# Scores of two heads issued back to back in two attention stages

### Which function is being tuned?

```python
# for each head and each tile of 128 queries, float32
s = q @ k.T * dh ** -0.5 + bias          # masks are part of the bias
p = exp(s - max(s));  o = (p @ v) / sum(p)
```

### What does the change do?

In B and N the scores of items n and n+1 are issued one after the other in each even step n, and none in odd steps. Banks for both are waited for first. The score banks become four (0 to 3) instead of three in these two attentions. Transposes and value products stay in their steps, and A and all other engines' programs are as they were.

```diff
-def te_attention(K, name, items, q, k, nk, val, ready, during=None):
+def te_attention(K, name, items, q, k, nk, val, ready, during=None, ahead=0):
-    t, scores = K.t, Ring(0, 1, 2)
+    t, scores = K.t, Ring(0, 1, 2, 3) if ahead else Ring(0, 1, 2)
...
     for n in range(N + 4):
-        if n < N:
-            qt, h = items[n]
+        due = range(n, n + 1 + ahead) if n < N and not (ahead and n % 2) else ()
+        us = [te_bank(K, scores.next(), (name, "s", s)) for s in due]
+        for s, u in zip(due, us):
+            qt, h = items[s]
             w = nk(qt)
-            u = te_bank(K, scores.next(), (name, "s", n))
-            for mark in ready if n == 0 else ():
+            for mark in ready if s == 0 else ():
                 t.wait_ge(*mark)
             t.matmul(u.ps[:, 0:w], q(h, qt), k(h, w), start=True, stop=True).then_inc(K.full[u.b], 1)
...
-                 during={9: lambda: te_norm_turn(K, "a", 2, 512)})
+                 during={9: lambda: te_norm_turn(K, "a", 2, 512)}, ahead=1)
...
-                 lambda qt: 512, lambda h, j: K.nv[:, j, pair_of(h)], [K.taken_out(("nv", 3))])
+                 lambda qt: 512, lambda h, j: K.nv[:, j, pair_of(h)], [K.taken_out(("nv", 3))], ahead=1)
```

### What did one profiled run look like?

One profiled execution on the slowest core, in us unless ns is written; L12 is line 12 of the kernel. 1 busy time (PEld: TensorE's weight loads), 2 busy tenths in 40 slices (PEclk: granted clock), 3 DMA queues, 4 the chain that ended last, 5 costly groups with the idle time before them and its releaser, 6 DMA issues.

```text
span 1265.2 us, 14739 instructions
## 1 busy us (share of the span) xinstructions
PE 1060.2 (84%) x6042; PEld 848.5 (67%) x6042; DVE 557.7 (44%) x855; ACT 434.5 (34%) x695; POOL 205.1 (16%) x244
## 2 busy tenths in 40 slices
PE   4989887999996847877999967699496998898986
PEld 3876666989984635843788734488385767675765
DVE  3553544544544424113545735534233333654543
ACT  4343533444443424313542122223114426212342
POOL 1600104000001223110000000013033000740001
PEclk9995987999997855988899877799697798998988
DMA  7750045565555281302102240023413042122030
GB/s 251 242 197 1 28 141 206 178 198 187 179 200 191 83 279 45 105 32 88 47 2 67 67 133 1 1 67 100 167 40 130 18 125 62 47 89 78 1 133 34
DMA packets 83782, 134.09 MB, mean 106 GB/s; under 512 B 4841, under 2 KB 42651, under 8 KB 83460
## 3 DMA queue, kind: packets, MB, share of 16 engines
q1 hardware_dynamic: 79520, 120.54, 29.2%
q0 software_dynamic: 3184, 8.08, 2.0%
q10 hardware_dynamic: 1012, 4.53, 1.0%
HBM read 132.04 MB, written 1.10 MB: 105 GB/s over the span
## 4 chain that ended last, share of the span: by engine, by line
PE 74%; ACT 7%; DVE 7%; DMA 4%; POOL 4%; issue 4%; POOLq 0%; ACTq 0%; DVEq 0%
PE banks L475 34%; PE banks L595 9%; PE banks L681 7%; PE banks L700 7%; PE banks L569 5%; PE banks L587 4%; PE banks L576 3%; DMA wraw<-in_l_w_mod 3%; ACT w_hi L982 2%; DVE w_lo L1388 2%; PE banks L518 1%; PE banks L545 1%; ACT probs L1000 1%; POOL arena L2155 1%; ACT uT_hi L1019 1%
## 5 line engine op out<-in xcount | busy, mean ns | idle before, releaser
L1388 DVE TENSOR_TENSOR w_lo<-wraw,w_hi 128x2048 fp32r<-128x2048 f32 (+2 forms) x74 | 174.7, 2362 | 253.3 <-ACT w_hi L982 253.3
L982 ACT CAST w_hi<-wraw 128x2048 fp32r<-128x2048 f32 (+2 forms) x74 | 137.5, 1860 | 258.1 <-PE banks L475 218.5
L475 PE MATMUL banks<-w_hi,uT_hi 128*128 128x512 f32 (+2 forms) x464 | 182.9, 394 | 2.9 <-DVE uT_lo L1401 2.7
L475 PE MATMUL banks<-w_lo,uT_hi 128*128 128x512 f32 (+2 forms) x464 | 181.0, 390 | 0.0
L475 PE MATMUL banks<-w_hi,uT_lo 128*128 128x512 f32 (+2 forms) x464 | 180.5, 389 | 0.0
L475 PE MATMUL banks<-uT_hi,w_hi 128*128 128x256 f32 (+1 forms) x264 | 93.7, 355 | 16.6 <-DVE w_lo L1388 9.5
L475 PEld LDWEIGHTS banks<-w_hi,uT_hi 128*128 128x128 f32 x464 | 90.7, 195 | 22.3 <-issue 5.3
L475 PEld LDWEIGHTS banks<-w_hi,uT_lo 128*128 128x128 f32 x464 | 90.3, 195 | 16.8
L475 PEld LDWEIGHTS banks<-w_lo,uT_hi 128*128 128x128 f32 x464 | 90.6, 195 | 16.1
L475 PE MATMUL banks<-uT_lo,w_hi 128*128 128x256 f32 (+1 forms) x264 | 90.9, 344 | 0.0
L475 PE MATMUL banks<-uT_hi,w_lo 128*128 128x256 f32 (+1 forms) x264 | 90.6, 343 | 0.0
(11 more groups left out here) (245 smaller groups left out, 1894.2 us busy)
## 6 DMA issues: line engine op xcount, KB each, us to landing
wraw<-in_l_w_in SPq DMA_DIRECT2D x26, 1024.0 KB, 5.2
wraw<-in_l_w_mod SPq DMA_DIRECT2D x21, 1024.0 KB, 5.2
wraw<-in_w_up SPq DMA_DIRECT2D x12, 1024.0 KB, 5.4
wraw<-in_w_down SPq DMA_DIRECT2D x10, 1024.0 KB, 5.1
wraw<-in_l_w_out SPq DMA_DIRECT2D x8, 1024.0 KB, 5.0
wraw<-in_w_in SPq DMA_DIRECT2D x6, 1024.0 KB, 6.3
H<-in_w_down SPq DMA_DIRECT2D x6, 1024.0 KB, 5.0
H<-in_w_up SPq DMA_DIRECT2D x4, 1024.0 KB, 5.3
```

Source lines behind the costliest of these rows:

```text
L475: m = t.matmul(u.ps[:, 0:n], l[x], r[y], start=(kc + k + j == 0), stop=(kc == kparts - 1 and k == kn - 1 and j == 2))
L982: a.copy(K.halves(name)[0], K.raw(name)).then_inc(K.sem("weights_hi"), 1)
L1388: v.tensor_tensor(lo, K.raw(name), hi.bitcast(F32), ALU.subtract).then_inc(K.sem("weights_lo"), 1)
```

### How fast was the old version?

| what | value |
|---|---|
| time, median of 3 runs | 1265.45 us (1264.9 to 1266.57) |
| the profiled execution's own time | 1266.47 us |
| span of the profile | 1265.2 us |
| TensorE matmul (PE) busy | 1060.2 us, 84% |
| VectorE (DVE) busy | 557.7 us, 44% |
| ScalarE (ACT) busy | 434.5 us, 34% |
| chain that ended last, share of TensorE | 74% |
| chain, share of the scores (L569) | 5% |

### What was expected?

TensorE was taken to bound both stages, with ScalarE taking over in the second attention. About 5.5 us from the neighbourhood attention and 1.5 to 2 from the second made about 7 us: 1258.3 us, between 1253.5 and 1263.2.

### Did it help?

The edit saved 1.3% of the run time.

The kernel after the change took 1248.65 us (median of 4 runs, 1246.94 to 1250.97) against 1265.34 us (4 runs) before it: a ratio of 0.9868, 95% interval 0.9847 to 0.9888. The prediction was 1258.3 us with a range from 1253.5 to 1263.2, so the direction was right and the gain, 16.7 us, was more than twice the 7 us that were forecast. The profiled execution took 1246.94 us, its span is 1245.6 us.

A forecast was written before the change was run, and what follows sets the result against it.

The forecast's parts named there:

- That TensorE sets the pace in both stages, and that the gain reaches the end: Neighbourhood and second attention: TensorE bounds both, TensorE work follows, so gains reach the end, about 7 us; 0.79 faster.
- The price of a pair, one and a half scores: Neighbourhood attention: two scores in different row groups take about 1.05 + 0.43 = 1.48 us instead of 2.10, saving 0.62.
- The second row that I had called in: Linear attention's context products: sixteen 256-wide scores in alternating row groups took 3.72 us, 0.23 each, cited for the overlap.
- The saving per steady pair of the neighbourhood attention: Neighbourhood attention: 0.77 us for each of six pairs behind the first four items, 4.6 us in all.
- That 0.15: Neighbourhood attention: one of a pair's two waits at the change back to full-row work goes, perhaps 0.15 us.
- The opening of the neighbourhood attention: Neighbourhood attention's start: the fourth score, 1.83 us in the low clock, moves into the opening wait; 1 us counted.
- That ScalarE would set the pace in the second attention: Second attention: ScalarE, already busy 5.68 of 8.70 us, sets the pace, leaving 1.5 to 2 us of some 2.5.
- The 2.5: Second attention: the saving in us on TensorE before ScalarE's limit, with about 0.4 us saved per pair.
- That idle time might pull the second attention down to the low clock: Second attention: more idle between matmuls drops it to the 0.50 clock, costing some 10 us; chance of slower 0.09.
- the 1272 us: Whole kernel: about 1272 us if the second attention falls to the 0.50 clock, costing some 10 us.

The follow-up runs named there:

- both profiles of the changed kernel: Kernel after the change, profiled first at 1246.94 us and again unchanged beside 19 runs of the kernel before: median there 1251.72 us, ratio 0.9915.

### Why was the forecast right in direction and too small?

The main cause of the gain is that two scores in different row groups of TensorE's array run side by side in full. A pair of 512-wide scores takes 1.06 us, where one alone took 1.05, and a pair of 256-wide ones 0.63 us, as one alone did. With the two heads of a pair in the same row group, and all else but the order of the heads as after the change, the pairs took 1.91 and 1.06 us, and the kernel 1258.56 us where the changed kernel took 1251.72 us on the same chip (before: 1263.17 us).

That holds for the neighbourhood attention above all. With the low clock lasting 6.8 us in both kernels compared, the pairs made it 46.64 - 37.98 = 8.7 us shorter; pairs of one row group, compared in the same way at 10.2 us of low clock, 47.79 - 45.55 = 2.2 us. In the second attention it is the smaller part: with both heads of a pair in one group that stage still took 29.05 us instead of 31.94, so that 2.9 of its 4.3 us come from issuing scores in succession and opening with four of them, which no run separates, and 1.4 from the overlap.

The Trainium skill, TensorEngine Tiling (Array Packing), section "Key Properties", says that tiles of the array operate independently and can load weights and multiply in parallel. This case's trace agrees: 1.06 us for a pair in two groups, 1.91 us in one.

Point by point:

- **That TensorE sets the pace in both stages, and that the gain reaches the end: right.** The second attention became 4.3 us shorter in both profiles of the changed kernel and the neighbourhood attention 9.5 and 9.4, 13.8 us together. The forecast was some 7 us. Of the some 6.5 us beyond it, 2.2 fall to the five steady pairs of the neighbourhood attention, 1.7 to its opening and some 2.5 to the second attention. With the pairs in the second attention alone the ratio was 0.9967, in the neighbourhood attention alone 0.9923.

- **The price of a pair, one and a half scores (1.48 us at 512 columns): the step that failed; a pair took 1.06 us.** That the two heads overlap was right, how far was not. I took from the trace of the kernel before that three scores issued together took 1.13 us and one 0.70, and put down 0.21 us for each further head. That mean hid a step: the second head, in the other group, costs nothing, and the third, in the first head's group, 0.43. After the change, two scores took 0.70 us and four took 1.13. The second row that I had called in, sixteen products of the linear attention in 3.72 us, could not tell the two readings apart: in a long stream, either one gives one score's streaming time per pair. Half a score for the second head would follow if it could start only when the first was in its last pass. Four scores whose first two use one group and whose last two use the other took 1.14 us, no more than four alternating ones, so that does not hold here.

- **The saving per steady pair of the neighbourhood attention: 1.20 us and not 0.77.** Two items take 3.87 us instead of 5.07. Of the 1.20 us, 0.85 is the overlap (4.72 us with both heads in one group). The other 0.35 comes from succession alone: the second score hides the start of its passes, and the longer transposes behind scores (0.59 us against 0.44) come once per pair. That 0.15 was sized rightly. The Trainium skill, TensorEngine Tiling (Array Packing), section "Key Properties", also says that a change of the tiling mode drains TensorE; the 0.15 us does not contradict it, while no run here isolates that drain.

- **The opening of the neighbourhood attention: too small.** I counted 1 us for the fourth score that moves into the opening wait. Up to the score of item 6 the stage became 16.86 - 13.33 = 3.5 us shorter: the fourth score left the path, the next pair cost one score in the low clock (2.01 us for both), and the clock came back earlier. The granted clock was at 0.50 for 6.8 us before, with TensorE busy all through it after its wait of 3.5 us, and for 3.4 us in both profiles of the changed kernel. The two stretches, of the kernel before and the kernel after (from:to, us, busy PE, PEld, DVE, ACT, POOL, granted clock, DMA share, GB/s):

```profile
1161.00:1167.80 6.80, 6.80 (x18) 3.46 (x18) 3.84 (x7) 2.96 (x9) 0.00 (x0) 0.50 0.26 99
...
1151.34:1154.75 3.41, 3.11 (x9) 1.31 (x10) 2.03 (x4) 2.19 (x7) 0.00 (x0) 0.50 0.49 190
```

  With the pairs in this attention alone, where the stage's program is the same as after the change, the clock was low for 6.8 us again and the stage took 37.98 us instead of 37.12. So the clock is worth about a microsecond of the 3.5, and that microsecond is not the pairs' own. The rest of the 9.5 us, 6.0, is five steady pairs at 1.20.

- **That ScalarE would set the pace in the second attention and leave 1.5 to 2 us of some 2.5: wrong, and the second step that failed.** It did get fuller, 6.91 of 8.00 us, but the chain stays on TensorE from pair to pair (TensorE busy 5.50 of 5.50 us there), and the stage gave 4.3 us. The 2.5 was too small as well: it counted 0.4 us a pair, and two items need 2.1 to 2.2 us instead of 2.88 (2.54 with both heads in one group). A smaller price does show where the normalised first branch is awaited. The chain of waits of the kernel after, behind the scores of items 8 and 9 (start us, us, what):

```profile
131.88 0.64 PE banks L570 x3
132.52 0.02 issue
132.54 0.41 DVE banks L1463
132.96 0.30 issue
133.26 0.42 DVE banks L1463
133.68 0.07 DVE stats L1463
```

  The last score ends 132.52 - 124.80 = 7.7 us after the first attention instead of 138.75 - 127.61 = 11.1, which is 3.4 us sooner. But the biases of both heads now come one after the other on VectorE, where before only item 9's was left, and the exponential of item 9 is only 2.7 us sooner. The items behind the normalisation gave another 1.4 us, and the way from the last value products to the output projection 0.2.

- **That idle time might pull the second attention down to the low clock: it did not.** The granted clock stayed at 1.00 from 127 to 146.5 us with TensorE busy 6.95 of 8.00 us in its first half. The first attention stayed at 0.50 with TensorE busy all the time. Busy time did not sort the two. Nor does a sum of the prediction give the 1272 us that it named for this case: 10 us on top of the forecast of 1258.3 would be 1268.

- **What is open:** the first comparison gave 16.7 us and the second 1263.17 x (1 - 0.9915) = 10.7 us by its ratio and 11.5 us between its medians, with the stages alike. The kernel before ranged from 1259.11 to 1268.95 us in 19 runs, and the opening before the second attention was 2.8 us shorter in one profile of the changed kernel and 1.6 us longer in the other. The 13.8 us of the stages, a ratio of 0.989, lie between the two.

### What carries over to other kernels?

Matmuls that use half of the array's rows are worth issuing in pairs from different row groups, directly in succession (here into different banks; one bank was not tried): alternating groups with full-row work in between cost 1.05 us for each 512-wide score, although the data lay right from the start. Succession alone is worth something too, 0.35 us of the 1.20 that a pair gained in the neighbourhood attention and about half of a pair's gain in the second, so a run with both heads in one group is what tells the two apart. When a price per item is read from a merged row of a few items, ask which of them share a resource before dividing: one, two, three and four items may cost one, one, two and two. A saving read on the busiest engine is checked at the next wait of the stage, where the paired items must pass one engine in turn.

### What did the hardware show unexpectedly?

Order within a burst did not matter for the overlap: four 256-wide scores, two of one row group and then two of the other, took 1.14 us, and alternating ones 1.13. In the trace the third of them, the first of its group, starts 0.01 us after the first and so 0.52 us ahead of the second, which was issued before it.

After the same kind of wait, 3.4 to 3.5 us of idle TensorE before the transposes, the granted clock of the neighbourhood attention stayed at 0.50 for 3.4 us in the two profiles of the changed kernel, for 6.8 with the pairs in this attention alone and before the change, and for 10.2 with the pairs in one row group as well as with the pairs in the second attention alone. The stage's program is the same in the changed kernel (3.4 us) and with the pairs in this attention alone (6.8 us), so these instructions alone do not decide it; what does stays open.
